# One cached tile's transposes moved: the block MLP's fourth tile now goes ahead of the rotated queries

**Profiler page.** How to read it: one execution, slowest core, us unless ns; L and a number is a source line. 1 busy time by engine, 2 the same in 40 slices (tenths; PEclk the granted TensorE clock), 3 DMA queues, 4 the chain that set the end, 5 groups by cost and what they waited for, 6 DMA issues and landing times.

```text
span 1219.0 us, 20689 instructions
## 1 busy us (share of the span) xinstructions
PE 1162.3 (95%) x8995; PEld 1033.6 (85%) x8995; DVE 563.3 (46%) x771; ACT 452.4 (37%) x756; POOL 351.2 (29%) x222
## 2 busy tenths in 40 slices
PE   5998999999899999999899998999999999999998
PEld 4997464456689999779899885989999999999998
DVE  5423144677335664466630442674444544422332
ACT  6324355577443125221442333143333333321111
POOL 0232110210233263134023200434444333334341
PEclk9998899999999999889999999999999999999999
DMA  6443240420705251213672335223232323222221
GB/s 194 127 125 86 87 122 1 138 70 1 251 31 174 70 172 45 69 53 123 222 281 84 137 157 191 70 70 104 71 104 70 104 70 104 72 94 96 76 81 74
DMA packets 91393, 130.13 MB, mean 107 GB/s; under 512 B 6676, under 2 KB 78728, under 8 KB 89000
## 3 DMA queue, kind: packets, MB, share of 16 engines
q1 hardware_dynamic: 83448, 101.71, 25.6%
q0 software_dynamic: 7856, 27.11, 6.6%
HBM read 120.38 MB, written 12.59 MB: 109 GB/s over the span
## 4 chain that ended last, share of the span: by engine, by line
PE 86%; DVE 7%; ACT 4%; issue 2%; DMA 1%; SPq 0%; DVEq 0%; ACTq 0%
PE ring L729 47%; PE hold L815 6%; PE ring L703 5%; PE ring L1209 2%; PE ring L1124 2%; PE ring L1223 2%; PE ring L1408 1%; PE ring L790 1%; PE ring L910 1%; PE ring L1490 1%; PE ring L1357 1%; PE ring L1471 1%; PE ring L921 1%; PE ring L713 1%; DVE weight_lo L622 1%
## 5 line engine op out<-in xcount | busy, mean ns | idle before, releaser
L622 POOL TENSOR_TENSOR weight_lo<-w_ring,weight_hi 128x1024 fp32r<-128x1024 f32 (+1 forms) x108 | 263.5, 2441 | 570.5 <-ACT weight_hi L1646 570.5
L1646 ACT ACTIVATE weight_hi<-w_ring 128x1024 fp32r<-128x1024 f32 (+1 forms) x135 | 140.3, 1040 | 396.0 <-PE ring L729 335.1
L729 PE MATMUL ring<-operand_hi,weight_hi 128*128 128x272 f32 (+1 forms) x1200 | 249.9, 289 | 2.8 <-DVE operand_lo L2845 1.7
L729 PE MATMUL ring<-operand_lo,weight_hi 128*128 128x272 f32 (+1 forms) x1200 | 249.0, 288 | 0.0
L729 PE MATMUL ring<-operand_hi,weight_lo 128*128 128x272 f32 (+1 forms) x1200 | 248.0, 288 | 0.0
L729 PEld LDWEIGHTS ring<-operand_hi,weight_hi 128*128 128x128 f32 (+1 forms) x1200 | 187.8, 188 | 7.1 <-issue 5.9
L729 PEld LDWEIGHTS ring<-operand_lo,weight_hi 128*128 128x128 f32 (+1 forms) x1200 | 187.7, 187 | 0.4
L729 PEld LDWEIGHTS ring<-operand_hi,weight_lo 128*128 128x128 f32 (+1 forms) x1200 | 187.7, 187 | 0.4
L1626 ACT ACTIVATE arena<-ring 128x1024 f32<-128x1024 f32 (+9 forms) x85 | 61.2, 727 | 101.7 <-PE ring L729 57.1
L815 PE MATMUL hold<-arena,w_ring 128*128 128x504 f32 (+1 forms) x192 | 79.6, 536 | 4.2 <-DVE arena L2257 3.0
L2750 DVE TENSOR_TENSOR x_res<-x_res,ring 128x544 f32<-128x544 f32 x24 | 17.3, 720 | 127.5 <-PE ring L729 127.2
(11 more groups left out here) (426 smaller groups left out, 2055.3 us busy)
## 6 DMA issues: line engine op xcount, KB each, us to landing
w_ring<-in_w_in SPq DMA_DIRECT2D x13, 1024.0 KB, 5.5
w_ring<-in_ffn_w_gate SPq DMA_DIRECT2D x11, 1024.0 KB, 5.3
w_ring<-in_ffn_w_up SPq DMA_DIRECT2D x11, 1024.0 KB, 5.3
w_ring<-in_ffn_w_down SPq DMA_DIRECT2D x8, 1024.0 KB, 5.1
arena<-in_cache_mem_k SPq DMA_DIRECT2D x6, 1024.0 KB, 7.5
arena<-in_cache_mem_v SPq DMA_DIRECT2D x5, 1024.0 KB, 10.5
w_ring<-in_ca_wk SPq DMA_DIRECT2D x4, 1024.0 KB, 5.1
w_ring<-in_ca_wv SPq DMA_DIRECT2D x4, 1024.0 KB, 5.3
```

Of the source, the lines that this page charges most:

```text
L622: self.ops.tensor_tensor(half_of(WL, self.x, kk, cols), w, half_of(WH, self.x, kk, cols).bitcast(F32), ALU.subtract).then_inc(sem("weights ...
L729: last = mm(ps[0:cols, hf * 512:hf * 512 + HALF], half_of((WH, WL)[pw], x, KT, cols)[:, i, :], (xh, xl)[px][:, k, hf * HALF:(hf + 1) * HAL ...
L1646: fn(half_of(WH, y, kk, cols), w, COPY).then_inc(sem("weights_hi"), 1)
```

**Old kernel.**

| what | value |
|---|---|
| median of the runs | 1214.78 us |
| the profiled execution: its own time, its span | 1220.85 us, 1219.0 us |
| PE busy | 1162.3 us (95%), x8995 |
| DVE busy | 563.3 us (46%) |
| ACT busy | 452.4 us (37%) |
| PE's share of the chain that ended last | 86% |
| DVE's share, ACT's share of that chain | 7%, 4% |

**Computes.**

```python
def compress(k, pe, w1, w2):
    ...
    ha = (seg + pe[0]) @ w1[0]
    hb = (seg + pe[1]) @ w1[1]
    h = jax.nn.gelu(ha[:, :-1] + hb[:, 1:])
    kc = h @ w2
...
    qr = rope(q, qpos).reshape(B, Tq, NSA_KV, NSA_GROUP, HEAD_DIM)
    s = jnp.einsum('btgrd,bngd->bgrtn', qg, kc).astype(jnp.float32) * scale
```

**Patch.** The fourth tile's item moves in the ring from behind the four rotated queries to ahead of them, and its eight transposes move to the same place in PE's program. The engines that copy each item out, their order, the gathers and all shapes are as before.

```diff
@@ plan()
         if rot == 0:
-            for n in range(3):
+            for n in range(4):
                 item("xk", 0, n)
...
-    item("xk", 0, 3)
     for x in (1, 2, 3, 4):
         tiles(x)
@@ TensorE's program
                 if rot:
-                    for n in range(3):
+                    for n in range(4):
                         for _ in cmp_transpose(0, n):
                             pass
                     pe.wait_ge(sem("q_rotated"), 1)
...
             pe.wait_ge(sem("w2_in"), 32)
-            for _ in cmp_transpose(0, 3):
-                pass
             cmp_hidden(0, cmp_tiles(1, 2), 3)
```

**After the run.** The edit hardly moved the run time (-0.41%).

The changed kernel takes 1211.76 us (median of 20 runs, 1204.75 to 1217.81), the kernel before 1217.43 us in the same series (20 runs, 1209.96 to 1221.15): ratio 0.9959, with a 95% interval from 0.9944 to 0.9975, so 3.0 to 6.8 us are gained; the two medians lie 5.7 us apart. In a second series (12 runs, and 35 of the kernel before) the ratio was 0.9975 (0.9940 to 1.0011), 3 us, with medians 1.8 us apart (1215.49 and 1217.24): there the gain is not clear of the scatter.

What follows compares the result with a forecast made beforehand. Where the change acts, PE was taken as bound by copies. An earlier start of 3.3 us plus 1.2 us of clock made 4.5 us, for a forecast of 1210.3 us, range 1205.0 to 1214.5.

Steps and rivals of the forecast that it cites:

- The start: First hidden product: the fourth tile's copy ends near 116.0 us, two queries remain, so it starts near 118.5 us, 3.3 us earlier.
- the full 5.7 us: First hidden product: a start earlier by all of DVE's idle time, refused because rotated queries move back behind the copies.
- The fall of the clock: PE's clock in the slice 113 to 114 us: expected to fall again, as the stretch before stays about as thin.
- no fall: PE's clock before the first hidden product: if it did not fall at all, the gain would be 8 to 9 us.
- The return of the clock: First hidden product: with the 3 us hole closed the clock may return earlier, counted as 1.2 of some 4.3 us.
- The total and its persistence: Whole kernel: 4.5 us gained, expected to last to the end because PE leads the chain of waits.
- The strongest way to be slower: Clock at half through the whole first hidden product, costing 12.7 us against 3.3 us: 1224 us; slower given 0.06.

**Why the prediction was right, and which of its steps missed.**

**The cause.** The changed kernel is 3.0 to 6.8 us faster (ratio 0.9959, interval 0.9944 to 0.9975). The main cause is that VectorE no longer waits for the fourth cached tile behind the rotated queries: its two copies became one block of 5.74 us, where 5.72 us of idle time lay between them. Counted from the start of the first cached transposes (107.04 us in the trace before), the first hidden product starts at 11.2 us instead of 14.6 us (means of three and two traces). The next hidden product that waits for a copy, the second one in what follows, starts 3.9 us earlier on average. When TensorE's gaps were filled with idle transposes, which kept its clock at full, it started at 34.89 us in the new order and at 36.87 us in the old one: 2.0 us are the order alone. The rest goes with the clock, and its size is rough. At the end of the kernel the 2 us are still there: span times mean granted clock, an estimate of the time at full clock, is 2.4 us less in the filled new order than in the filled old one (12 runs each, standard error 0.5).

**The start.** Forecast were 3.3 us, from the copies: the fourth tile's copy ends right behind the second's, but two rotated queries remain between it and the hidden product. The traces have just that, queries in two pairs behind the two copies, and 3.4 us on average (2.9 to 4.3). The forecast counted the queries at the half clock; in the new trace whose clock fell as early as in the old order the start came 2.9 and 3.2 us earlier than in the two old ones, and with the clock held at full 2.0 us earlier. The forecast of the full 5.7 us was rightly refused: two pairs of queries wait for VectorE now.

**The fall of the clock.** Forecast was a fall at the same place, as the stretch before it stays thin. This step missed in part. In the three traces of the new order the clock fell 10.9, 7.7 and 6.6 us after the first cached transposes, in two of the old order at 6.4 and 6.9 us. It still falls each time, and with idle transposes in the gaps it does not fall at all. The forecast gave 8 to 9 us for no fall; with the gaps filled in the new order the second hidden product came 8.0 and 6.6 us earlier than in the two old traces. Where the clock falls differs between executions of one kernel; whether the order moves it as well is not shown. By the Trainium skill, "TensorE: Matmul & The Clock Gate", Part 1 (the HAM clock gate), the activity watch is free-running and is not reset at a kernel's start, so that the same kernel leaves the half clock at different points. The Trainium skill says this of the rise; here the fall moved as well, by 4.3 us for one and the same kernel, and no run here shows whether the watch is the reason.

**The return of the clock.** Forecast was that the closed gap brings it back earlier, so that less of the hidden work runs at half, for 1.2 us. This term was sized too high, as far as five traces tell: between the starts of the two hidden products the new order gained 0.5 us on average. The hidden work at half clock lasted 3.8, 6.4 and 8.6 us in its traces and 8.7 and 6.1 us in those of the old order, so that the scatter is larger than the term. More of what the clock gave, about 1.4 us, came ahead of the hidden product and is in the 3.4 us of the start. That closing the gap brings the clock back rests on one trace: with only the gap of 3.04 us filled in the old order, the hidden product started no earlier (14.52 us), the clock was back before it, and the second hidden product came at 38.85 us instead of 42.87 and 41.45. Over 12 runs that kernel shows no gain (ratio 0.9996, 0.9965 to 1.0027), and its mean granted clock is the old order's (0.983). Its profiled execution also has clock falls elsewhere; whether more of them belong to the idle transposes was not tested.

**The total and its persistence.** Forecast were 4.5 us, kept to the end; measured were about 5 us in the first series and 3 us in the second, whose interval includes no change, and 3.9 us stand at the second hidden product. From there to the end, less what the clock costs in each execution, both kernels need the same within the scatter (1051.9 and 1049.7 us in the old order, 1051.2, 1050.0 and 1051.8 us in the new one). That 1211.76 us came so near to the forecast 1210.3 us is in part luck. The forecast took its base, 1214.78 us, from three runs, where 20 runs of the kernel before have 1217.43; from that base a gain of 4.5 us would give 1212.9. And clock falls behind the changed stretch, which differ between executions, cost 17.2 us in the trace before and 7.2 us in the first one after.

**The strongest way to be slower.** It had the clock at half through the whole first hidden product, 1224 us. In no trace did that happen: the latest return in the new order was at 129.2 us, 8.6 us after the hidden product had started, and more than half of that product ran at full clock.

**What to carry to other kernels.**

When an engine idles between two like jobs, ask what stands in the queue between their inputs, and whether it could stand behind them; then count what is pushed back in turn, as the first cost of the new order (here two queries, so that 5.7 us of idle time gave 3.4). Near thin stretches of TensorE the clock's fall and return also move from execution to execution (10.9, 7.7 and 6.6 us for the fall here): take several traces before a half-clock stretch is credited to a change, and measure the order alone by filling the gaps with idle work in both versions. When runs of one kernel scatter by 1%, compare a local interval from a shared event, and account for the rest by the clock's windows, or by each run's span times its mean granted clock.

**What the runs showed of the hardware that was not expected.**

The time of a run follows the mean granted clock: among 35 runs of the kernel before, the fastest (1210.31 us) had 0.988 and the slowest (1227.71 us) 0.976, the work being the same; the correlation of the two over these runs is -0.97. The half-clock stretches behind 160 us come and go between executions of the same kernel: in the kernel before, the window from 480 to 500 us had a clock of 0.74 in the first trace and 0.91 in the second.

The clock can stay at half long after TensorE has work again. In the changed kernel's third trace TensorE was busy from 118.03 us on and the clock rose at 129.24, 11.2 us later; in its first trace it fell at 119.06, 1.9 us after TensorE had taken up work at 117.14 behind two short gaps, and was back at 122.46 us. By the Trainium skill, "TensorE: Matmul & The Clock Gate", Part 1, "the default state is throttled, and activity releases the throttle"; the runs agree in so far as idle transposes of the identity, whose output nobody reads, held the clock at 1.00 through the whole stretch in both orders.
